# The last stage of a decoder-step kernel: two row tiles instead of one combined by TensorE, squared and scaled from PSUM

### Which function is being tuned?

```python
def decoder_layer(x, ...):
    ...
    x = x + hierarchical_moe(rms_norm(x, lp['norm_ffn']), lp)   # two experts per token, each with a gate weight
    return x, ...

def rms_norm(x, gain):
    xf = x.astype(F32)
    y = xf * lax.rsqrt(jnp.mean(xf * xf, axis=-1, keepdims=True) + NORM_EPS)
    return (y * gain.astype(F32)).astype(x.dtype)

y_prompt = rms_norm(xp, norm_final)   # (1, 512, 1024)
y_sample = rms_norm(xs, norm_final)   # (8, 1, 1024)
```

### What does the change do?

TensorE combines tiles 0 and 2 instead of tile 0 alone: tile 2 gets two diagonal matrices in the unused `sel` region and two banks (4 and 5). Ahead of them TensorE runs 12 matmuls of 128x512 whose result nobody reads (`kept_busy`), waits for the sample rows' load, and runs 4 more. ScalarE no longer copies tile 0 out: for tiles 0 and 2 it squares each half in its bank and joins the two sums through the bias of the logarithm. VectorE scales both tiles straight from their banks, half by half, into `x`. VectorE's order goes from combine 4, combine 1, scale 4, combine 2, scale 1, scale 0, combine 3, scale 2, scale 3 to combine 4, combine 1, scale 4, scale 1, combine 3, scale 0, scale 2, scale 3. ScalarE's order is written out: root 4, first half of 0, root 1, rest of 0, both halves of 2, root 3.

```diff
@@ -418,7 +418,8 @@
         xTe = [arena[:, o:o + D].rearrange("p (k n) -> p k n", k=KD) for o in (at["PR"] + 6 * D, at["hA"] + NXG * D)]
         xTo = arena[:, at["PR"] + 6 * D:at["PR"] + 6 * D + KD * BS].rearrange("p (k n) -> p k n", k=KD)
         silu, act_e, actT = [arena[:, at["maskAB"] + i * BS:at["maskAB"] + (i + 1) * BS] for i in range(3)]
-        diag = [arena[:, at["maskAB"] + (2 + i) * P:at["maskAB"] + (3 + i) * P] for i in range(2)]
+        diag = {0: [arena[:, at["maskAB"] + (2 + i) * P:at["maskAB"] + (3 + i) * P] for i in range(2)],
+                2: [sel[:, 1 + i, :] for i in range(2)]}
         gfin = arena[:, at["tokV"] + 1024:at["tokV"] + 2048]
         wr = STr[:, 256:256 + KD * 36].rearrange("p (k n) -> p k n", k=KD)
         rbias = STr[:, 544:580]
@@ -484,6 +485,8 @@
         in_row_o = route_region(J * P).rearrange("p (j r) -> p j r", j=J)
         assert off[0] <= KD * NT, off[0]
         banks = [ctx.enter_context(nc.psum_tensor(f"bank{i}", [P, 512], F32)) for i in range(BANKS)]
+        on_pe = {0: [banks[2], banks[6]], 2: [banks[4], banks[5]]}
+        halves_of = {t: [small[:, 56 + 3 * i + n:57 + 3 * i + n] for n in range(3)] for i, t in enumerate(on_pe)}
 
 
         vec_d = nc.dram_tensor("vec_d", (6, NS, 512), F32, kind="Internal").ap()
@@ -1813,13 +1816,17 @@
                 pe.wait_ge(s_vx, NE)
 
             pe.wait_ge(s_diag, 1)
-            pe.wait_ge(s_yl[0], 16)
-            for n, o in enumerate((banks[2], banks[6])):
-                cols = slice(n * 512, (n + 1) * 512)
-                mm(o[:, :], ident, x[:, 0, cols], True, False)
-                for j in range(2):
-                    mm(o[:, :], diag[j], expert_rows(0, j)[:, n, :], False, j == 1)
-                last[0].then_inc(s_pC, 1)
+            kept_busy(banks[7], 12)
+            pe.wait_ge(s_yl[TILES], 16)
+            kept_busy(banks[7], 4)
+            for t, pair in on_pe.items():
+                pe.wait_ge(s_yl[t], 16)
+                for n, o in enumerate(pair):
+                    cols = slice(n * 512, (n + 1) * 512)
+                    mm(o[:, :], ident, x[:, t, cols], True, False)
+                    for j in range(2):
+                        mm(o[:, :], diag[t][j], expert_rows(t, j)[:, n, :], False, j == 1)
+                    last[0].then_inc(s_pC, 1)
 
         @block.scalar
         def _(act):
@@ -2112,19 +2119,36 @@
             with act.Else():
                 act.wait_ge(s_pY, NE)
             act.preload_act_table_set("natural_log_exp_and_others")
-            combined = 0
-            for t in FINAL_ORDER:
+
+            def half_squared(t, n):
+
+                act.wait_ge(s_pC, 2 * list(on_pe).index(t) + n + 1)
+                return act.activation(junk[:, 0:512], on_pe[t][n][:, :], ACT.Square, accum_out=halves_of[t][n])
+
+            def first_half_squared(t):
+                link(half_squared(t, 0))
+                link(act.activation(halves_of[t][2], halves_of[t][0], ACT.Identity, scale=1.0 / D, bias=small[:, 41:42]))
+
+            def root_of_halves(t):
+                ms = small[:, t:t + 1]
+                link(half_squared(t, 1))
+                link(act.activation(ms, halves_of[t][1], ACT.Ln, scale=1.0 / D, bias=halves_of[t][2]))
+                act.activation(ms, ms, ACT.Exp, scale=-0.5).then_inc(s_sq3, 1)
+
+            def root_of_rows(t, combined):
                 R = tile_rows(t)
-                if t == 0:
-                    for n, o in enumerate((banks[2], banks[6])):
-                        act.wait_ge(s_pC, n + 1)
-                        link(act.copy(x[:, 0, n * 512:(n + 1) * 512], o[:, :]))
-                else:
-                    combined += 1
-                    act.wait_ge(s_comb, combined)
+                act.wait_ge(s_comb, combined)
                 ms = small[0:R, t:t + 1]
                 link(act.activation(junk[0:R, :], x[0:R, t, :], ACT.Square, accum_out=ms))
                 inverse_root(ms, D, small[0:R, 41:42]).then_inc(s_sq3, 1)
+
+            root_of_rows(TILES, 1)
+            first_half_squared(0)
+            root_of_rows(1, 2)
+            root_of_halves(0)
+            first_half_squared(2)
+            root_of_halves(2)
+            root_of_rows(3, 3)
 
         @block.vector
         def _(dve):
@@ -2706,8 +2730,10 @@
                 if b + 3 < NE:
                     rows_out(b + 3)
 
-            ts(diag[0], ident, cw[0][:, at_route[0]:at_route[0] + 1], None, ALU.mult)
-            ts(diag[1], ident, cw[1][:, at_route[0]:at_route[0] + 1], None, ALU.mult).then_inc(s_diag, 1)
+            for t in on_pe:
+                for j in range(2):
+                    ins = ts(diag[t][j], ident, cw[j][:, at_route[t]:at_route[t] + 1], None, ALU.mult)
+            ins.then_inc(s_diag, 1)
             beyond = dve.value_load(eidI[0:1, OVER:OVER + 1], min_val=0, max_val=OVER)
             with dve.If(beyond > 0):
                 dve.wait_ge(s_ys[0], 16 * (NE // NB3))
@@ -2759,16 +2785,21 @@
                 R = tile_rows(t)
                 dve.wait_ge(s_sq3, FINAL_ORDER.index(t) + 1)
                 ms = small[0:R, t:t + 1]
-                stt(x[0:R, t, :], x[0:R, t, :], ms, gfin[0:R, :], ALU.mult, ALU.mult).then_inc(s_res, 1)
+                if t in on_pe:
+                    for n, o in enumerate(on_pe[t]):
+                        cols = slice(n * 512, (n + 1) * 512)
+                        ins = stt(x[:, t, cols], o[:, :], ms, gfin[:, cols], ALU.mult, ALU.mult)
+                    ins.then_inc(s_res, 1)
+                else:
+                    stt(x[0:R, t, :], x[0:R, t, :], ms, gfin[0:R, :], ALU.mult, ALU.mult).then_inc(s_res, 1)
 
             dve.wait_ge(s_gfin, 16)
             combined(TILES)
             combined(1)
             final_rows(TILES)
-            combined(2)
             final_rows(1)
+            combined(3)
             final_rows(0)
-            combined(3)
             final_rows(2)
             final_rows(3)
 
```

### What did one profiled run look like?

One profiled execution on the slowest core, in us unless ns is written; L12 is line 12 of the kernel. 1 busy time (PEld: TensorE's weight loads), 2 busy tenths in 40 slices (PEclk: granted clock), 3 DMA queues, 4 the chain that ended last, 5 costly groups with the idle time before them and its releaser, 6 DMA issues.

```text
span 722.4 us, 15702 instructions
## 1 busy us (share of the span) xinstructions
PE 656.6 (91%) x6712; PEld 487.8 (68%) x6712; DVE 339.0 (47%) x714; ACT 213.0 (29%) x583; POOL 107.9 (15%) x138
## 2 busy tenths in 40 slices
PE   6999999999988989897899999999998999999933
PEld 5874688888877878786755457775545577777711
DVE  3330025994127978874742231447655422222217
ACT  5340212322525344356312011323211022222224
POOL 0040000000064950000000000000000243433210
PEclk9999999999999999997899999999899899999966
DMA  9932405000210010034033803424659899999545
GB/s 274 367 118 72 161 0 175 1 0 1 66 42 34 4 62 5 5 69 173 11 117 74 346 0 117 120 86 142 238 208 393 330 385 408 405 406 403 228 150 225
DMA packets 44698, 115.98 MB, mean 161 GB/s; under 512 B 10339, under 2 KB 14877, under 8 KB 43324
## 3 DMA queue, kind: packets, MB, share of 16 engines
q1 hardware_dynamic: 39172, 104.30, 39.7%
q0 software_dynamic: 4864, 8.53, 3.2%
q10 hardware_dynamic: 592, 2.13, 0.7%
HBM read 107.98 MB, written 16.25 MB: 172 GB/s over the span
## 4 chain that ended last, share of the span: by engine, by line
PE 82%; DVE 8%; ACT 4%; DMA 3%; issue 2%; SPq 0%; POOL 0%; POOLq 0%; DVEq 0%; ACTq 0%
PE bank L986 61%; PE bank L1745 8%; PE bank L990 5%; PE bank L1759 5%; PE bank L1731 3%; DMA arena<-hn_d,arena 1%; PE bank L1753 1%; DVE arena L2431 1%; DVE arena L2399 1%; ACT arena L1940 1%; DMA arena<-in_x_prompt 1%; ACT arena L1960 1%; DVE arena L2286 1%; DMA arena<-pair_d 1%; DVE arena L2313 1%
## 5 line engine op out<-in xcount | busy, mean ns | idle before, releaser
L986 PE MATMUL bank<-arena 64*64 64x64 f32 (+14 forms) x4912 | 490.5, 305 | 39.7 <-DMA arena<-pair_d 10.9
L986 PEld LDWEIGHTS bank<-arena 64*64 64x64 f32 (+4 forms) x4912 | 355.9, 159 | 163.8 <-issue 99.5
L1745 PEld LDWEIGHTS bank<-arena 128*64 128x64 f32 x1024 | 57.0, 135 | 19.5 <-issue 19.4
L941 POOL DMA_INDIRECT arena<-hn_d,arena x16 | 16.7, 1044 | 322.6 <-DVE arena L2658 298.9
L990 PE MATMUL bank<-arena 128*128 128x128 f32 (+4 forms) x392 | 53.0, 285 | 10.5 <-DMA arena<-in_tables 4.8
L1745 PE MATMUL bank<-arena 128*64 128x128 f32 x1024 | 62.0, 272 | 0.0
L990 PEld LDWEIGHTS bank<-arena 128*128 128x128 f32 (+4 forms) x392 | 46.6, 158 | 22.1 <-issue 6.4
L2694 DVE TENSOR_TENSOR arena<-bank,arena 128x512 f32<-128x512 f32 x32 | 22.1, 692 | 54.7 <-PE bank L1731 54.7
L1861 ACT COPY arena<-bank 128x260 f32<-128x260 f32 x40 | 14.8, 376 | 102.7 <-PE bank L986 102.7
L945 POOL DMA_INDIRECT pair_d<-arena x32 | 31.8, 993 | 60.5 <-ACT arena L2100 51.4
L1759 PE MATMUL bank<-arena 128*64 128x512 f32 x128 | 34.5, 618 | 0.9 <-ACT arena L2096 0.9
(11 more groups left out here) (232 smaller groups left out, 537.6 us busy)
## 6 DMA issues: line engine op xcount, KB each, us to landing
arena<-in_w_exp_gate SPq DMA_DIRECT2D x32, 512.0 KB, 10.9
arena<-in_w_exp_up SPq DMA_DIRECT2D x32, 512.0 KB, 12.7
arena<-in_w_exp_down SPq DMA_DIRECT2D x32, 512.0 KB, 13.8
arena<-in_w_in SPq DMA_DIRECT2D x4, 2048.0 KB, 9.0
arena<-in_x_prompt SPq DMA_DIRECT2D x8, 512.0 KB, 5.5
arena<-in_w_out SPq DMA_DIRECT2D x2, 2048.0 KB, 9.2
arena<-in_cache_mem_k SPq DMA_DIRECT2D x8, 512.0 KB, 8.2
arena<-in_cache_mem_v SPq DMA_DIRECT2D x8, 512.0 KB, 4.0
```

Source lines behind the costliest of these rows:

```text
L941: pool.indirect_dma_start(dst, None, hn_d, bass.IndirectOffsetOnAxis(rows.bitcast(U32), 0), bounds_check=NT - 1, oob_is_err=False).then_in ...
L986: last[0] = pe.matmul(out, lhsT, rhs, start=start, stop=stop, skip_group_check=True)
L1745: ins = pe.matmul(o[BS * g:BS * g + BS, 0:2 * BS].rearrange("p (a f) -> p a f", a=2), rows[:, k, :], w[:, 0:2, lo:lo + BS], start=k == 0, ...
```

### What were the times without the change?

| | us |
|---|---|
| median of 3 runs | 725.14 |
| range | 724.25 to 728.23 |
| the profiled execution | 724.36 |
| its span in the profile | 722.4 |
| busy: TensorE matmul / VectorE / ScalarE | 656.6 / 339.0 / 213.0 |
| last expert product starts | 690.28 |
| loads of `pair_d` issued | from 696.96 |
| last VectorE instruction starts | 718.07 |

### What did the forecast say?

The prediction took VectorE, not TensorE, to bound the last stage: 2.56 us less for one combination, 0.2 us more for bank reads, the end 2.35 us earlier. It forecast 722.8 us, range 721.0 to 725.0.

### Faster or slower?

New time over old: 1.008, so slower.

| | before | with the change |
|---|---|---|
| median | 726.61 us (20 runs) | 732.33 us (20 runs) |
| range | 723.91 to 735.72 | 727.23 to 736.57 |
| ratio, 95% interval | | 1.008, 1.0061 to 1.0098 |
| the profiled execution / its span | 724.36 / 722.4 us | 731.11 / 728.7 us |

The ratio is worth 5.8 us, with an interval of 4.4 to 7.1 us (726.61 x 0.0061 to 0.0098). A decrease of 2.35 us had been forecast.

What follows compares the result with a forecast made beforehand.

Steps and rivals of the forecast that it cites:

- the price of a call: Last stage, TensorE: twelve matmuls took 7.77 us in the old trace; 0.75 us each at half clock.
- nothing is limited by TensorE: Last stage: VectorE works almost without a gap from tile 1's rows at 704.64 to its last scaling's end at 719.35.
- tile 2 would take 4.5 us even at half clock: Last stage, TensorE: tile 2's products start about 707 and leave its root ready for 714.3.
- the fillers matter little beyond insurance: TensorE ahead of tiles 0 and 2: tile 2's products are in time even at half clock throughout, 4.5 us.
- the 0.75 us of the prediction: TensorE, last stage: time of each of five matmuls for tile 2 at half clock throughout.
- The start at 707: TensorE, last stage: tile 2's products begin at about 707 and take 4.5 us at half clock.
- The rival: Last stage: clock falls, fillers run until about 706, VectorE held some 2 us, 725.8 us; slower by over 0.5%: chance 0.07.
- as before: ScalarE, last stage: tile 1's root is ready at 708.99, unchanged, so its scaling on VectorE ends at 710.3.
- The VectorE sum: Last stage: one combination less, 2.56 us, bank reads 0.2 us more; the end moves from 719.35 to 717.0.
- an estimate of 1.38 us: VectorE scaling a tile from two banks of 512 columns: 2 x 0.69 us against 1.28 us from SBUF.

### Why was the prediction wrong?

**The main cause.** The sixteen filler calls hold TensorE for 15.4 us (from 695.56 to 711.0), so the two tiles' real products start some 7 us after tile 0's rows can be read (estimated 704.0: tile 1's came at 706.41, and prompt tiles land 2.4 us apart). TensorE ended 28.13 us after the last expert product, against 23.64 us in the same kernel without fillers, and those 4.5 us are the slowdown: from that product to the end of the span it is 35.49 us with the fillers, 30.94 us without them and 31.04 us before the change. The fillers put alone into the old kernel cost 0.74% (ratio 1.0074, 730.53 against 726.14 us); the change without them cost nothing (725.82 us, ratio 0.999); with twice as many the stage grew by 13.7 us, which is 32 more MATMULs of 0.43 us.

**The step that failed: the price of a call, and with it "nothing is limited by TensorE".** The prediction took TensorE's line of the old trace, twelve MATMULs in 7.77 us, and priced a written call as one of them; it said that tile 2 would take 4.5 us even at half clock, from about 707, and that the fillers matter little beyond insurance. But the old kernel wrote six calls for those twelve records. One fp32 call of 512 columns with 128x128 weights is two MATMULs, 0.86 us at full clock, and 1.7 us at half. (A single MATMUL at half clock takes 0.86 us; the 0.75 us of the prediction came from a window whose 3.75 us of work hold four and a part of the fifth.) Tile 2 took 5.2 us at full clock, and two tiles without fillers took 12.55 us. At the same clock, each TensorE term was half of what it should have been or less, and the fillers fell outside the sum. The start at 707 was wrong too: the old trace has TensorE on tile 0 until 710.02. By the right price tile 2's products end at 710.02 + 5.2 = 715.2, and with the 4.26 us that the work behind them took, the last instruction ends at 719.5, an estimate, where the old one ended at 719.35: no gain even without a filler. The Trainium skill, in "FP8 and Floating Point Precision", section "TensorE Precision Notes", says that a true fp32 product takes four passes through the array; an estimate by it and by the full clock of 2.4 GHz is 4 x 512 / 2.4 = 853 ns a call, and the trace agrees (2 x 0.43 us).

**The rival came near in kind and was too small.** The prediction named as the strongest way to a slower kernel, at 725.8 us, that the fillers run late and that ScalarE, which waits for tile 0's first half ahead of tile 1's root, holds VectorE back. Both waits came: ScalarE was idle for 7.68 us, VectorE for 6.23 us. But it had the fillers end at 706 and only with the clock at half; on the same time axis they ended at 709.2 (711.0 in the new trace, whose last expert product ended 1.85 us later), with the clock full from 698.5 on. So a case held for unlikely needed no bad luck at all. Nor did the held-back root end last: VectorE idled another 1.16 us for tile 2's root, and the last instruction ended 4.25 us after TensorE, as in the kernel without fillers (4.26 us). Even there tile 1's root was not ready "as before": it came 18.7 us after the last expert product instead of 17.6 us, behind tile 0's first half. No run changes that order alone. The Trainium skill, in "PSUM — Partial Sum Buffer", section "Engine vs sequencer instructions", calls the queues of ScalarE and VectorE strictly first in, first out; the trace agrees, since tile 1 was combined at 709.0 and its square, behind the wait, began at 714.68.

**What bounds the stage was read half right.** VectorE looked nearly gapless in the old trace from tile 1's rows on: it idled 0.58 us ahead of its last instruction and 0.34 us ahead of tile 0's scaling.

```profile
712.48 1.28 DVE L2762 SCALAR_TENSOR_TENSOR arena<-arena 128x1024 f32<-128x1024 f32 x1 [0.34 <-ACT arena L1836]
```

The gap of 0.34 us was the mark of a chain that ran through TensorE: the old kernel ended 9.33 us after TensorE did, and with fillers alone, 4.2 us later in all, it was 9.32 us. VectorE and TensorE were almost level, and the change took 2.56 us from one of them and put 5.2 us or more on the other.

**The VectorE sum was right, but off the path.** One combination of 2.56 us less, and half-bank scalings at 1.41 us for two against an estimate of 1.38 us, should have ended VectorE's work 2.35 us sooner. With no fillers and TensorE's 24 product MATMULs cut to 16 it ended 2.6 us sooner (25.36 against 27.99 us after the last expert product), and the kernel took 722.48 us, 0.57% less than before (ratio 0.9943). With all 24, TensorE ended at 23.64 us instead of 18.66 us, the work behind it takes 4.26 us, and the sum is 27.90 us: the gain was spent on TensorE to a tenth of a microsecond.

**What stays open.** The profiled spans differ by 6.3 us, of which 4.45 us lie after the last expert product. The other 1.85 us lie ahead of it, where the engines do the same work. That point came at 690.14 to 693.21 us in the seven profiles, early in two kernels with all fillers or more (690.14 and 691.57 us) and late in one with none (693.20 us), so it is more likely scatter than part of the change. With the fillers doubled, the stage after that point grew by 18.2 us against the old kernel, and the measured ratio of 1.0243 is worth 17.6 us (15.3 to 20.0), which leaves no need for more. The runs do not settle it: the measured 5.8 us have 4.4 us as the low end of their interval.

### What carries over to other kernels?

Price a call from the number of records that it leaves: count the calls in the source against the xN of the profile's line before multiplying. Filler matmuls that still run when the data has landed hold back the real ones: here 16 more calls were added to the end one to one, and even half of them ended 1.7 us too late. No run here has fillers that end before the data comes. They need a length measured against the landing of the load, not only against the clock. When two engines are nearly level, taking work from one and giving it to the other has to be summed for both, and a wait written ahead of ready work (here tile 0's half ahead of tile 1's root) hands the lateness on, here 6.23 us of idle time on VectorE, although TensorE's end came last.

### What did the runs show of the hardware that was not expected?

- TensorE's clock was at half after little rest. After an idle time of 2.35 us the changed kernel's fillers ran at 0.50 for 3.0 us; with the fillers halved, the clock was low already in the last expert product (1.97 us for its four MATMULs, against 1.08 us), and a filler MATMUL took 0.86 us until 700.3 us, 6 us after the first. How much a filler of a given length warms thus differed from one run to the next.
- What warming gave back here was small: 24 product MATMULs took 12.55 us without fillers and 10.3 us behind them, 2.2 us for 15.4 us of filler time.
